# One norm pipeline for two tiles, no shared column group, write-backs from ScalarE over five uses, last norm split

### What is the reference?

```python
h = x
for layer in range(2):
    hn = rmsnorm(h, norm_mix_g[layer])
    if layer == 0:
        z = hn @ even_w_in                     # 1536 columns
        za = gelu(z[..., :1024]); u, v = za[..., :512], za[..., 512:]
        ya = u * (W_s @ layernorm(v) + b_s)    # per block of 128 positions
        yb = (pooled(z[..., 1024:]) @ w_pool) * scale
        h = h + concat([ya, yb]) @ even_w_out
    else:
        z = hn @ odd_w_in                      # 2560 columns
        yc = silu(layernorm(depthwise_conv31(a * sigmoid(g)) + b_dw))
        yd = bg * depthwise_conv3(cg * xin)
        h = h + concat([yc, yd]) @ odd_w_out
    hf = rmsnorm(h, norm_ffn_g[layer])
    h = h + (silu(hf @ wg) * (hf @ wu)) @ wd   # 2816 hidden columns
return rmsnorm(h, final_norm_g)
```

### What does the change do?

Seven parts. (1) The blocks of the first two tiles pass the first norm in one pipeline, and projection V of each block follows two blocks behind. (2) At the start only the first weight unit, then the second, is issued; the rest of the look-ahead comes after five blocks, and the constants `cw`, `dw`, `cvec` get a semaphore of their own. The spatial weights are prepared after the first tile's U projection. (3) `JOINT` is 0: no column group of the first feed-forward is shared by tiles 0 and 1; the taps of the first odd layer run 5 per step instead of 7. (4) Write-backs are issued from ScalarE's queue instead of SyncE's, and the use at which a unit is written back is spread over five uses. (5) The transposes of the fourth tile's first three norms go to TensorE. (6) Both pool maps run before the first output block. (7) In the last tile the odd layer's feed-forward norm is split: the first two steps take the first 384 columns, then the last block's transpose is issued, then the other 128.

```diff
--- before.py
+++ after.py
@@ -24,7 +24,7 @@
 SLOT = 4096
 NSLOT = 5
 W = T + 32
-JOINT = 1
+JOINT = 0
 
 KPARTS = ((0, 8), (8, 15), (15, 22))
 
@@ -187,20 +187,15 @@
 
     if u[1] in ("in0", "out0"):
         return 1 if u[1] == "in0" else 0
-    if u[1] == "out1":
-        return 2
-    if u[1] == "in1":
-        return 2 if u[3] < 1024 else 3
-    if u[0] == "down":
-        if u[1] == 0:
-            return 1 + u[2]
-        return {0: 1, 8: 2, 15: 3}[u[3]]
-    if u[0] == "gu":
-        return 1 + u[1]
-    j = u[3] // 512
-    if u[2] == 0:
-        return 0 if j < JOINT else 1 + j % 2
-    return 1 + (2 * j + (u[1] == "up")) % 3
+    if u[1] in ("in1", "out1"):
+        return 2 + UNIT_AT[u] % 3
+    if u[0] == "down" and u[1] == 0:
+        return 1 + u[2]
+    if u[0] == "gu" and u[1] == 0:
+        return 1
+    if u[0] == "kn" and u[2] == 0:
+        return 1 + u[3] // 512 % 2
+    return 1 + UNIT_AT[u] % 5
 
 
 def _build(tpc, order, seen):
@@ -286,17 +281,17 @@
         return b
 
     esem = {e: es.enter_context(nc.semaphore(f"sem_{e}")) for e in ("pe", "act", "dve", "pool")}
-    dsem_names = ["c", "cc", "ci", "g0", "g1"] + [f"x{i}" for i in range(3 * NBLK)] + [f"ost{i}" for i in range(4)]
+    dsem_names = ["c", "c2", "cc", "ci", "g0", "g1"] + [f"x{i}" for i in range(3 * NBLK)] + [f"ost{i}" for i in range(4)]
     dsem_names += [f"t{i}" for i in range(NHN)]
     dsem_names += [f"{k}{i}" for i in range(NSLOT) for k in ("w", "k", "l")]
     dsems = {n: es.enter_context(nc.semaphore(f"dsem_{n}")) for n in dsem_names}
-    P.group_sems = {"c", "cc"}
+    P.group_sems = {"c", "c2", "cc"}
 
     def kF(i):
         return ("F", i)
 
-    def cload(dst_ap, src_ap, key):
-        P.dma("sp", lambda e, d=dst_ap, s=src_ap: e.dma_start(out=d, in_=s), "c", writes=[key])
+    def cload(dst_ap, src_ap, key, sem="c"):
+        P.dma("sp", lambda e, d=dst_ap, s=src_ap: e.dma_start(out=d, in_=s), sem, writes=[key])
 
     def ccast(dst_ap, src_ap, key, sem="cc"):
         P.dma("pool", lambda e, d=dst_ap, s=src_ap: e.dma_start(out=d, in_=s), sem, writes=[key])
@@ -363,7 +358,7 @@
             total = sum(k * n for _, k, n in parts)
             kt = nc.dram_tensor(f"kept{len(kept)}", [128, total], BF16, kind="Internal")
             kept[u] = (kt, nth + 1)
-            P.dma("sp", lambda e, d=kt, a=wring[s][:, 0:total]: e.dma_start(out=d.ap(), in_=a), f"k{s}",
+            P.dma("act", lambda e, d=kt, a=wring[s][:, 0:total]: e.dma_start(out=d.ap(), in_=a), f"k{s}",
                   reads=[("w", s, 0), ("w", s, 1)], writes=[("kept", u)])
         views = [wring[s][:, off:off + k * n].rearrange("p (k n) -> p k n", k=k) for off, k, n in parts]
         return views, [("w", s, 0), ("w", s, 1)]
@@ -446,7 +441,7 @@
               reads=keys + [("rsd", r), ("g", gs)], writes=dkeys if dst is not None else hnkeys(s))
 
     def by_dma(t, gi):
-        return 3 <= t and (gi < 3 or t + 1 < NT)
+        return (4 <= t and gi < 3) or (gi == 3 and 3 <= t < NT - 1)
 
     def dma_transpose(s, dsts):
         (ap, c0, n, keys), = dsts
@@ -744,6 +739,8 @@
         (view,), wk = use(U_U)
         for t in ts:
             even_u(t, view, wk)
+            if t == 0:
+                prepare_spatial()
             for b in blocks_of(t):
                 spatial(t, b)
         done()
@@ -808,7 +805,8 @@
                 out=dst[:, off + sg[0]:off + sg[1]], in0=pu, in1=Fp[st][:, sg[0]:sg[1]], op=ALU.mult),
                 reads=[("ps", bu), kF(st)], writes=dkeys)
 
-    def ffn_up(ts, lead, js=range(6), hook=None):
+    def ffn_up(ts, lead, js=range(6), hook=None, split=None):
+
 
         for j in js:
             if j < 5:
@@ -819,9 +817,18 @@
                 (vg, vu), wg = use(("gu", lead))
                 wu = wg
                 nun = 1
+            if split is not None and j == 0:
+                for sg in ((0, 384), (384, T)):
+                    for fc in range(2):
+                        up_step(vg, wg, vu, wu, fc, fc, hB, lambda sg: B_KEYS[3:] if sg[0] else B_KEYS[:3], [sg],
+                                actT[:, fc, :], 32, [("act", fc)])
+                    if sg[0] == 0:
+                        split()
             for t in ts:
                 for oc in range(4 if j < 5 else 2):
                     fc = j * 4 + oc
+                    if split is not None and fc < 2:
+                        continue
                     if lead == 0:
                         dst, off, dk = act_home(t, fc)
                         up_step(vg, wg, vu, wu, oc, fc, esrc(t), lambda sg, t=t: ekeys(t, sg), esegs(t), dst, off, dk)
@@ -1034,22 +1041,26 @@
     load_tile(0)
     hold.append(1)
 
-    def start_rest():
-        hold.clear()
+    def start_next():
         for dst, src, key in ((wpool, wpool_d, "wpool"), (pgen, pgen_d, "pgen"), (pfirst, pfirst_d, "pfirst"),
                               (pprev, pprev_d, "pprev")):
             ccast(dst[:].rearrange("p g d -> p (g d)"), src.ap(), key)
-        lookahead()
+        issue_load(1)
+        issued[0] = 2
         P.raw_wait("sp", "w0", 16)
-        load_tile(1)
-        load_rows(HALO32, 96, 32, hkeys(2, 1))
         cload(avec[:], avec_d.ap(), "avec")
         cload(Fp[8][:, 0:512], wsT_d.ap(), kF(8))
         cload(Fp[9][:, 0:128], maskT_d.ap(), kF(9))
         cload(Fp[7][:, 0:512], bsbc_d.ap(), kF(7))
-        cload(cw[:], cw_d.ap(), "cw")
-        cload(dw[:], dw_d.ap(), "dw")
-        cload(cvec[:], cvec_d.ap(), "cvec")
+        load_tile(1)
+
+    def start_rest():
+        hold.clear()
+        lookahead()
+        load_rows(HALO32, 96, 32, hkeys(2, 1))
+        cload(cw[:], cw_d.ap(), "cw", "c2")
+        cload(dw[:], dw_d.ap(), "dw", "c2")
+        cload(cvec[:], cvec_d.ap(), "cvec", "c2")
         prefetch_g()
         flush_g()
 
@@ -1079,18 +1090,19 @@
 
 
     def first_v(t, view, wk):
-        blocks = blocks_of(t)
+        if t > 0:
+            return
+        blocks = [(0, b) for b in blocks_of(0)] + [(1, b) for b in blocks_of(1)]
 
         def between(i):
-            if t == 0 and i == 0:
+            if i == 0:
+                start_next()
+            if i == 4:
                 start_rest()
             if i > 0:
-                even_v(t, blocks[i - 1], view, wk)
-        pipelined(norm_tasks(t, 0, g0), between)
-        even_v(t, blocks[-1], view, wk)
-        if t == 1:
-            v_rest()
-            prepare_spatial()
+                even_v(*blocks[i - 1], view, wk)
+        pipelined(norm_tasks(0, 0, g0) + norm_tasks(1, 0, g0), between)
+        even_v(*blocks[-1], view, wk)
 
     in_even([0, 1], first_v)
     prefetch_g()
@@ -1100,8 +1112,9 @@
 
     def before_out(t):
         if t == 0:
+            pool_map(0)
             pool_rest()
-        pool_map(t)
+            pool_map(1)
         norm1[t] = norm_tasks(t, 1, g1)
         step1[t] = staged(norm1[t])
 
@@ -1121,7 +1134,7 @@
         if t == 0 and pre and fc > 0:
             pre.pop(0)()
     ffn_up([0, 1], 0, range(JOINT), first_hook)
-    ffn_up([0], 0, range(JOINT, 6))
+    ffn_up([0], 0, range(JOINT, 6), first_hook)
     ffn_down(0, 0, 0)
     tasks = norm_tasks(0, 2)
 
@@ -1141,7 +1154,7 @@
     for i in range(NT):
         nxt = i + 1 < NT
         if nxt:
-            ffn_up([i + 1], 0, range(6) if i else range(JOINT + 1, 6), hook=lambda t, fc: pump(3 if i else 7))
+            ffn_up([i + 1], 0, range(6) if i else range(JOINT + 1, 6), hook=lambda t, fc: pump(3 if i else 5))
             pump(len(bg))
             ln_copies()
             ffn_down(i + 1, 0, 0)
@@ -1162,7 +1175,6 @@
             step3 = staged(norm_tasks(i, 3))
             out_odd(i, lambda b: step3())
             step3()
-            step3()
             prefetch_g()
         pre = []
 
@@ -1174,7 +1186,7 @@
                 pre.extend(split_norm(i + 2, 0))
             if fc >= 16 and pre:
                 pre.pop(0)()
-        ffn_up([i], 1, hook=hook)
+        ffn_up([i], 1, hook=hook, split=None if nxt else step3)
         run(pre)
         if i + 2 < NT:
             in_even([i + 2])
```

### What does the profiler show before the change?

How to read it: one execution, slowest core, us unless ns; L and a number is a source line. 1 busy time by engine, 2 the same in 40 slices (tenths; PEclk the granted TensorE clock), 3 DMA queues, 4 the chain that set the end, 5 groups by cost and what they waited for, 6 DMA issues and landing times.

```text
span 2751.3 us, 38322 instructions; the slowest of 8 cores (2738.7 to 2751.3 us)
## 1 busy us (share of the span) xinstructions
PE 2602.8 (95%) x12802; PEld 1239.8 (45%) x13042; DVE 1570.5 (57%) x2360; ACT 712.2 (26%) x1237; POOL 305.4 (11%) x556
## 2 busy tenths in 40 slices
PE   4899978999999899989999999999999999999998
PEld 2466533444444444434444444444444444444443
DVE  3431496773647636477365855478364873579722
ACT  3431212333132122222222222132223222231221
POOL 3000101121021110200101101010101101010000
PEclk9999999999999999989999999999999999999999
DMA  9358698998899985798756857475454656464342
GB/s 217 77 98 133 117 211 154 187 174 187 238 190 212 184 220 191 179 228 206 201 186 197 221 181 234 146 229 177 146 212 149 228 172 196 161 186 165 132 175 100
DMA packets 155664, 495.01 MB, mean 180 GB/s; under 512 B 89392, under 2 KB 89904, under 8 KB 112592
## 3 DMA queue, kind: packets, MB, share of 16 engines
q1 hardware_dynamic: 132720, 351.58, 39.4%
q0 software_dynamic: 22752, 140.96, 29.2%
HBM read 532.79 MB, written 63.96 MB: 217 GB/s over the span
## 4 chain that ended last, share of the span: by engine, by line
PE 78%; DMA 10%; issue 4%; DVE 4%; ACT 1%; POOL 1%; SPq 1%; DVEq 0%; ACTq 0%; POOLq 0%
PE ps L377 78%; DMA sb_wr<-w_units 5%; DMA kept<-sb_wr 4%; DMA sb_cvec<-cvec 1%; DVE sb_acc L904 1%; POOL sb_rsd L421 1%; DVE sb_actT L807 1%; PE ps L460 0%; DVE sb_h L780 0%; DMA sb_hA<-sb_hnt 0%; ACT sb_hnt L435 0%; ACT sb_Fall L805 0%; DVE sb_h L443 0%; DVE sb_hnt L443 0%; SPq L306 0%
## 5 line engine op out<-in xcount | busy, mean ns | idle before, releaser
L377 PE MATMUL ps<-sb_hA,sb_wr 128*128 128x512 bf16 (+1 forms) x4409 | 870.7, 357 | 16.7 <-DMA sb_hA<-sb_hnt 4.0
L377 PE MATMUL ps<-sb_hB,sb_wr 128*128 128x512 bf16 x3134 | 702.7, 383 | 41.4 <-DMA sb_wr<-w_units 20.0
L904 DVE SCALAR_TENSOR_TENSOR sb_acc<-sb_hc,sb_cw,sb_acc 128x512 f32<-128x512 bf16 x960 | 664.9, 751 | 0.0
L377 PEld LDWEIGHTS ps<-sb_hA,sb_wr 128*128 128x128 bf16 x4480 | 438.1, 98 | 442.8 <-issue 23.6
L377 PE MATMUL ps<-sb_wr,sb_actT 128*128 128x512 bf16 (+1 forms) x2780 | 623.1, 380 | 6.5 <-ACT sb_actT L463 2.8
L377 PEld LDWEIGHTS ps<-sb_hB,sb_wr 128*128 128x128 bf16 x3200 | 314.0, 99 | 425.8 <-issue 60.9
L780 DVE TENSOR_TENSOR sb_h<-ps,sb_h 128x512 f32<-128x512 f32 (+1 forms) x260 | 166.7, 686 | 512.9 <-PE ps L377 512.9
L805 ACT ACTIVATE sb_Fall<-ps 128x512 f32<-128x512 f32 (+1 forms) x374 | 213.7, 573 | 948.8 <-PE ps L377 684.2
L807 DVE TENSOR_TENSOR sb_actT<-ps,sb_Fall 128x512 bf16<-128x512 f32 (+1 forms) x370 | 245.2, 663 | 371.5 <-PE ps L377 340.7
L377 PEld LDWEIGHTS ps<-sb_wr,sb_actT 128*128 128x128 bf16 (+1 forms) x2844 | 275.7, 98 | 343.6 <-issue 19.7
L435 ACT ACTIVATE sb_hnt<-sb_h 128x1024 bf16<-128x1024 f32 x161 | 168.8, 1050 | 365.9 <-DVE sb_h L780 354.3
(11 more groups left out here) (97 smaller groups left out, 948.2 us busy)
## 6 DMA issues: line engine op xcount, KB each, us to landing
sb_wr<-kept SPq DMA_DIRECT2D x200, 1024.0 KB, 6.3
sb_wr<-w_units POOLq DMA_DIRECT2D x97, 1024.0 KB, 14.3
kept<-sb_wr SPq DMA_DIRECT2D x38, 1024.0 KB, 13.2
sb_wr<-kept SPq DMA_DIRECT2D x40, 896.0 KB, 4.6
sb_wr<-w_units POOLq DMA_DIRECT2D x24, 896.0 KB, 11.2
sb_g<-grow SPq DMA_DIRECT2D x38, 512.0 KB, 8.9
sb_h<-x SPq DMA_DIRECT2D x33, 512.0 KB, 11.1
out<-sb_h POOLq DMA_DIRECT2D x32, 512.0 KB, 4.9
```

The source lines that it names most:

```text
L377: P.pe(lambda e: e.matmul(out, lhsT, rhs, start=start, stop=stop), reads=reads, writes=[("ps", bank)])
L904: P.dve(lambda e: e.scalar_tensor_tensor(out=at, in0=src, scalar=col, in1=at, op0=ALU.mult, op1=ALU.add), reads=[("hc", c), "cw", ("acc", ...
```

### What were the times without the change?

| | |
|---|---|
| time, median of 2 runs | 2762.16 us (2760.4 to 2763.92) |
| profiled execution, its own time | 2752.87 us |
| span of the slowest core in it | 2751.3 us (cores 2738.7 to 2751.3) |
| TensorE busy | 2602.8 us (95%) |
| VectorE busy | 1570.5 us (57%) |
| ScalarE busy | 712.2 us (26%) |
| GpSimd busy | 305.4 us (11%) |
| moved by transfers | 495.01 MB, 180 GB/s on average |
| granted TensorE clock, mean | 0.987 |

### Faster or slower?

New time over old: 1.0248, so slower.

The changed kernel takes 2836.28 us (median of 11 runs, 2813.87 to 3128.25), the kernel before beside it 2758.7 us. The ratio, which leaves disturbed executions out and so is not the quotient of the medians, is 1.0248, 95% interval 1.0214 to 1.0283: slower by 2.5%, outside the forecast range. The profiled execution took 2839.94 us; its cores span 2747.6 to 2838.4 us, where before they lay between 2738.7 and 2751.3.

The account below looks back on a forecast made before the run. TensorE, with 2602.8 us of work in a 2751.3 us span, was taken to bound the kernel. The sum was 2762 - 20 - 15 - 10 + 8 - 5 = 2720 us, range 2695 to 2750.

Parts of the forecast that it names:

- The step that failed: 180 to 600 us: TensorE's 23.6 us of waits for fresh weights shrink, with write-backs out of SyncE's queue; 10 us gained.
- The 25 additional float32 loads: Whole run: full-precision weight loads grow from 121 to about 146; no cost for them in the sum.
- The queue: Middle: write-backs no longer stand in SyncE's queue, which helps shrink weight waits; part of the 10 us gained there.
- The rival that was named: Third to sixth tiles: 25 more loads fill transfer queues, weight waits triple; 2777 us; slower by over 2% given 0.04.
- The start: Start of the run: shorter TensorE waits for normed rows, spatial weights and the pool map; 20 us gained.
- The taps at five per step: Middle: VectorE's convolution taps spread over 18 steps instead of 14, shortening waits for its gated product; 15 us gained.
- The transposes that went back to TensorE: Fourth tile: three norms' 96 transposes return to TensorE; 8 us lost.
- The split norm of the last tile: End of the run: splitting the norm hides about 5 us.

### Why was the prediction wrong?

**The main cause.** The change made the kernel 2.5% slower because of one of its seven parts, whose two halves together cost 4.6 to 5.0%: the new uses at which the bfloat16 form of the weights is written back to device memory, and the write-backs from ScalarE's queue in place of SyncE's. With both undone and all else as changed the kernel takes 2709.1 us, 0.9758 of the time before (interval 0.9708 to 0.9807; 0.980 against the kernel before as it ran beside the other runs, on another chip). The new uses alone, put into the kernel before, cost 1.84%. They keep float32 weight loads going in the tiles from the fifth on (35 after 1180 us in place of 15), and there these meet transposing transfers of the normed rows. While both are in flight, 20 us rows of the trace show the transfer engines counted as full and moving 28 to 70 GB/s; on the slowest core four transposes hold SyncE for up to 71.97 us, and TensorE waits up to 50.4 us at once. With all transposes on TensorE and the same 146 float32 loads no transfer wait over 6.0 us is left, and the time is 0.9987 of before.

**The step that failed** is the gain of 10 us that was put on TensorE's waits for weights: they were to shrink, since fewer write-backs fall on the early uses and none stands in SyncE's queue. The 25 additional float32 loads were named, but in the sum they cost nothing, and no reason was given for that. Before, the slowest core waited 23.6 us for float32 loads and 4.0 us for transposes; after, 61.0 us and 74.5 us. That the two kinds of transfer slow each other was not seen, though the trace of before holds it. There four transposes among float32 loads issued at 885.74 to 902.37 us held SyncE for 31.31 us, and four with no such load near for 6.82 us:

```profile
895.61 31.31 SPq L453 DMA_TRANSPOSE sb_hA<-sb_hnt  x4
```

```profile
1485.42 6.82 SPq L453 DMA_TRANSPOSE sb_hA<-sb_hnt  x4
```

The waits did not shrink in the early tiles either, before the holes. Up to 1000 us TensorE waits for float32 loads, in the mean of the eight cores, 10.6 us in the kernel before and 16.5 in the changed one. With the other parts of the change kept it is 10.4 us with the old uses and SyncE's queue, 12.2 with the new uses alone, and 23.5 with ScalarE's queue alone: the move to ScalarE's queue lengthens them, and the new uses win back only some of it.

**The queue** was taken for a gain, and is a cost: 1.3 to 1.7% with the old uses, some 36 to 47 us. A write-back in ScalarE's program order leaves late, and since GpSimd issues the weight loads and also computes the norms' scale, a late free slot delays a norm; in the trace with the old uses one such chain leaves TensorE idle for 7.6 us, and a like wait stands on every core of every kernel with that queue. The longer waits for float32 loads (28.1 us against 17.3 in the mean of the cores) are another part; where the rest lies no run shows.

**The rival that was named**, transfer queues that the additional loads keep full for longer, so that weight waits triple, charged the right loads by the wrong mechanism. Without transposing transfers beside them the same 146 loads leave no wait over 6.0 us. It ended at 2777 us; those waits grew 2.6 times (61.0 against 23.6), near the tripling, but the waits for transposes were not in it, nor was the clock: in the holes the granted clock falls to 0.50, its lower level of 1.2 GHz, after TensorE has stood still.

**What held.** The start: TensorE's first output product of the second tile begins at 105.9 to 110.2 us over the eight cores in place of 129.3 to 132.3, some 21 us gained against 20 forecast. The taps at five per step: the waits for the gated product fall from 21.3 to 8.1 us, 13 against 15. The transposes that went back to TensorE cost 6.0 us (40.1 against 34.1) where 8 were forecast. With the two harmful halves undone, ScalarE's first step of the convolution's layer norm starts, on core 0, at 427.5 us in place of 470.7, and its last step, in the last tile, at 2540.3 in place of 2589.5. Before:

```profile
L997 ACT ACTIVATE sb_mixO<-sb_Fall,sb_cvec x32: 797/813/814, 470.7 to 2589.5; 128x512 bf16<-128x512 f32 x32
```

and with both undone:

```profile
L1009 ACT ACTIVATE sb_mixO<-sb_Fall,sb_cvec x32: 797/813/814, 427.5 to 2540.3; 128x512 bf16<-128x512 f32 x32
```

So on core 0 43 us are gained by the time of that first step and 49 by the last. In the mean of the eight cores it is 37 us and 47 us: the six other parts did more than the 32 us (20 + 15 + 5 - 8) given to them.

**What else missed.** The split norm of the last tile, forecast at 5 us, gave next to nothing. TensorE's wait for the normed rows at the end falls from 3.7 to 1.7 us, but the wait for their copies after the transpose rises from 1.3 to 2.6. From the last layer-norm step above to the end of the span it takes 151.9 us before and 151.4 with both halves undone, in the mean of the eight cores.

**What stays open.** No run shows which of the two kinds of transfer holds up the other, or why, with the write-backs on SyncE's queue at the new uses, four transposes hold SyncE for 70.63 us on one core and for 24.77 us on another, with the same loads around them. The six other parts were not timed one by one.

### What carries over to other kernels?

Spreading loads evenly over a run is no gain by itself: look at what else uses the transfer engines where the loads move to, and keep float32 loads that cast on the way apart from transposing transfers, or turn the rows on TensorE while such loads last. Room in the average share of the transfer engines did not help here; look for the worst overlap of the two kinds. Before moving a transfer's issue to a computing engine, ask what stands ahead of it in that engine's program, and what waits for the buffer that it frees.

### What did the runs show of the hardware?

- A transposing transfer of 128 x 1024 values lands in a median of 3.9 us in the kernel before (at most 30.1) and took up to 68.6 us after, beside float32 loads that cast. The Trainium skill, "Advanced Engine Details and Errata", section "X-Bar Transpose (TRN2)", says that transposing transfers are as fast as regular ones on this chip; with both halves undone the trace agrees, with a median of 3.8 us into one of the two buffers and 5.8 into the other, where two plain transfers of the same 256 KB land in 2.8 and 5.2 us; beside such loads it does not.
- 64 of these transfers make up 67,581 of 143,282 packets: with all transposes on TensorE 75,701 packets are left, so each takes about 1,056.
- The Trainium skill, "DMA: Bandwidth & Descriptors", section "Issuing engines are not separate DMA queues", says that starting transfers from several engines at once saves only the sequencer's time to start them. The trace agrees that the transfers themselves gain little: with the old uses the 38 write-backs of 1024 KB land in a median of 13.4 us from ScalarE's queue and 13.7 from SyncE's. Yet the move of 46 write-backs from SyncE to ScalarE cost 1.3 to 1.7%, a part of it through the order of the issuing engine's program.
- The share of the transfer engines can be counted above 1 (1.33) while 28 GB/s are moved: in that row a full queue is not a high rate.
